# Alternating two tiles' convolution branches, and a new order in the first block, in a two-layer hybrid decoder

### What does this kernel compute?

```python
def trunk_layer(x, c, conv_prefix, attn_fn, ...):
    mod = jnp.einsum('bd,de->be', jax.nn.silu(c), w_ada) + b_ada       # (N, 6D)
    sh1, sc1, ga1, sh2, sc2, ga2 = [m[:, None, :] for m in jnp.split(mod, N_MOD, axis=-1)]
    h = rms_norm(x, g_pre1) * (1 + sc1) + sh1
    proj = jnp.einsum('bld,de->ble', h, w_in)
    b_g, c_g, xc, q, k, v, gates = jnp.split(proj, SPLITS, axis=-1)
    conv_out, conv_tail = short_conv(c_g * xc, conv_prefix, conv_w)
    y_conv = jnp.einsum('blc,cd->bld', b_g * conv_out, w_br_conv)
    attn_out, k_tail, v_tail = attn_fn(q, k, v, rel_table, sinks)
    y_attn = jnp.einsum('bla,ad->bld', attn_out, w_br_attn)
    g_conv, g_attn = jnp.split(jax.nn.sigmoid(gates), N_BRANCH, axis=-1)
    mixed = jnp.einsum('bld,de->ble', g_conv * y_conv + g_attn * y_attn, w_o)
    x = x + ga1 * rms_norm(mixed, g_post1)
    h2 = rms_norm(x, g_pre2) * (1 + sc2) + sh2
    ff = jnp.einsum('blf,fd->bld', jnp.square(jax.nn.relu(jnp.einsum('bld,df->blf', h2, w_ff1))), w_ff2)
    return x + ga2 * rms_norm(ff, g_post2), conv_tail, k_tail, v_tail
```

### What does the change do?

In each block, A's product w_br_conv no longer follows A's convolutions at once: its tiles alternate with b_g and the convolutions of B. The last squares of a norm stand at a place of their own in the plan, after the last gate or other dense step that was behind them. Dense products leave banks 0 and 1 to the scores from A's q tile 6 on. In the first block A does only two gates before B's q, k and v, and then the gates of A and B alternate; B's input, the halo's input and the convolution state are loaded later, and the halo's steps move back.

```diff
--- before.py
+++ after.py
@@ -165,17 +165,17 @@
         if nxt and c > 0:
             out.append((at["res"][c + 1], ("sq", pre) + nxt + (c - 2,)))
     if nxt:
-        out.append((at["res"][7], ("sq", pre) + nxt + (6,)))
+        out.append((at["sq"], ("sq", pre) + nxt + (6,)))
         out.append((at["pre"], ("rms", pre) + nxt))
         for c in range(0, NCH, 2):
             out.append((at["nrm"][c], ("nrm", pre) + nxt + (c,)))
     return out
 
 
-AT_WO = {"rms": 1, "res": (3, 3, 5, 5, 7, 7, 9, 9), "pre": 14, "nrm": (15, 15, 16, 16, 17, 17, 18, 18)}
-AT_FF1 = {"rms": 1, "res": (3, 3, 4, 4, 6, 6, 8, 8), "pre": 12, "nrm": (12, 12, 13, 13, 15, 15, 17, 17)}
-AT_FF2 = {"rms": 1, "res": (1, 1, 3, 3, 5, 5, 7, 7), "pre": 11, "nrm": (11, 11, 11, 11, 13, 13, 13, 13)}
-AT_GATE = {"rms": 1, "res": (3, 3, 5, 5, 6, 6, 8, 8), "pre": 12, "nrm": (12, 12, 13, 13, 15, 15, 16, 16)}
+AT_WO = {"rms": 1, "res": (3, 3, 5, 5, 7, 7, 9, 9), "sq": 11, "pre": 14, "nrm": (15, 15, 16, 16, 17, 17, 18, 18)}
+AT_FF1 = {"rms": 1, "res": (3, 3, 4, 4, 6, 6, 8, 8), "sq": 9, "pre": 12, "nrm": (12, 12, 13, 13, 15, 15, 17, 17)}
+AT_FF2 = {"rms": 1, "res": (1, 1, 3, 3, 5, 5, 7, 7), "sq": 7, "pre": 11, "nrm": (11, 11, 11, 11, 13, 13, 13, 13)}
+AT_GATE = {"rms": 1, "res": (3, 3, 5, 5, 6, 6, 8, 8), "sq": 9, "pre": 12, "nrm": (12, 12, 13, 13, 15, 15, 16, 16)}
 
 
 def woven(units, extras):
@@ -211,12 +211,19 @@
     return out
 
 
-def conv_block(t, l):
-
-    out = [("dense", t, l, "bg", 0)]
+def conv_work(a, b, l):
+
+    out = [("dense", a, l, "bg", 0)]
     for m in range(1, NCH):
-        out += [("dense", t, l, "bg", m), ("conv", t, l, m - 1)]
-    return out + [("conv", t, l, 7)] + pair(t, l, "brc", 0) + [("dense", t, l, "brc", m) for m in range(2, NCH)]
+        out += [("dense", a, l, "bg", m), ("conv", a, l, m - 1)]
+    out += [("dense", b, l, "bg", 0), ("conv", a, l, 7), ("dense", b, l, "bg", 1), ("conv", b, l, 0)]
+    for m in range(NCH):
+        out.append(("dense", a, l, "brc", m))
+        if m < 6:
+            out += [("dense", b, l, "bg", m + 2), ("conv", b, l, m + 1)]
+        elif m == 6:
+            out.append(("conv", b, l, 7))
+    return out + pair(b, l, "brc", 0) + [("dense", b, l, "brc", m) for m in range(2, NCH)]
 
 
 def attention_events(a, b, l):
@@ -257,9 +264,6 @@
     plan = [("sq", "pre1", 0, 0, c) for c in range(0, NCH, 2)] + [("rms", "pre1", 0, 0)]
     plan += [("mod", 0, "sc1"), ("mod", 0, "sh1")]
     plan += [("nrm", "pre1", 0, 0, c) for c in range(0, NCH, 2)]
-    first_b = [(9 + c // 2, ("sq", "pre1", 1, 0, c)) for c in range(0, NCH, 2)] + [(13, ("rms", "pre1", 1, 0))]
-    first_b += [(14 + c // 2, ("nrm", "pre1", 1, 0, c)) for c in range(0, NCH, 2)]
-    first_b.insert(6, (15, ("h_norm",)))
     cgxc = [(kind, m) for m in range(NCH) for kind in ("cg", "xc")]
     ff1 = [("ff1", m) for m in range(32)]
     for group in range(NTILE // 2):
@@ -271,24 +275,33 @@
 
             last = (group - 1, 1) if l == 0 else (group, 0)
 
-            for t in (a, b):
-                p = head_block(t, l, [("q", m) for m in range(6)])
+            def q_k_v(t):
                 kv = [("dense", t, l, "k", 0), ("v", t, l)]
                 if TL[t].has_s:
                     kv += [("kvout", l, 1), ("kvout", l, 2)]
-                p += [(7, kv + ([("diag", group, l)] if t == b else []))] + dense_block(t, l, [("gate", m) for m in range(12)], 8)
-                extras = []
-                if t == 1 and l == 0:
-                    extras = [(1, ("h_aff",)), (5, ("h_kv",))]
-                if t == a:
-                    extras = first_b if last[0] < 0 else norm_chain(2 * last[0] + 1, last[1], "post2", AT_GATE)
-                plan += woven(p, extras)
+                return head_block(t, l, [("q", m) for m in range(6)]) + [(7, kv)]
+
+            def gates(first, last):
+                return [("gate", m) for m in range(first, last)]
+
+            if (group, l) == (0, 0):
+
+                extras = [(7, ("sq", "pre1", b, 0, c)) for c in range(0, NCH, 2)] + [(9, ("rms", "pre1", b, 0))]
+                extras += [(9, ("nrm", "pre1", b, 0, c)) for c in range(0, NCH, 2)]
+                plan += woven(q_k_v(a) + dense_block(a, l, gates(0, 2), 8), extras)
+                plan += woven(q_k_v(b), [])
+                p = dense_block(a, l, gates(2, 6)) + dense_block(b, l, gates(0, 6), 4)
+                p += dense_block(a, l, gates(6, 12), 10) + dense_block(b, l, gates(6, 12), 16)
+                plan += woven(p, [(2, ("h_norm",)), (5, ("diag", group, l)), (5, ("h_aff",)), (9, ("h_kv",))])
+            else:
+                plan += woven(q_k_v(a) + dense_block(a, l, gates(0, 12), 8), norm_chain(2 * last[0] + 1, last[1], "post2", AT_GATE))
+                plan += woven(q_k_v(b) + dense_block(b, l, gates(0, 12), 8), [(7, ("diag", group, l))])
             plan += mods(1)
 
             plan += [("dense", a, l, "q", m) for m in (6, 7)]
             work = [("dense", a, l) + s for s in cgxc] + ([("h_u",)] if a == 0 and l == 0 else []) + [("carry", a, l)]
             work += [("dense", b, l, "q", m) for m in (6, 7)] + [("dense", b, l) + s for s in cgxc] + [("carry", b, l)]
-            work += mods(2) + conv_block(a, l) + conv_block(b, l) + mods(3)
+            work += mods(2) + conv_work(a, b, l) + mods(3)
             plan += with_attention(work, attention_events(a, b, l)) + [("kvcopy", group, l)]
 
             for t in (a, b):
@@ -589,6 +602,9 @@
 
         def dense(t, l, kind, m):
             g = TL[t]
+            if (kind, m, g.side) == ("q", 6, 0):
+
+                held["attention"] = True
             i, half = slice_of(kind, m)
             k = WINDEX["pass", g.group, l, i]
             lo = first_column(kind, t, l)
@@ -653,7 +669,8 @@
                 for c in range(NCH):
                     h_ready("pre1", t, l, c)
                     ins = mm(bank(b)[:, j * 128:(j + 1) * 128], hb[g.side][:, c, j * 128:(j + 1) * 128], wv[:, c, 128:256], c == 0, c == NCH - 1)
-            ps_full.done(ins, ("v", t, l), *([("w", k)] if g.side == 1 and not g.has_s else []))
+
+            ps_full.done(ins, ("v", t, l), *([("w", k)] if g.side == 1 and not g.has_s and (t, l) != (1, 0) else []))
             bank_of["v", t, l] = b
             emptied[b] = (v_evac, ("v", t, l))
 
@@ -700,11 +717,12 @@
             claim(b)
             k = WINDEX["pass", 0, 0, W_KV]
             wv = wview(k, 8)
+            pe.wait_ge(a_norm, "hh")
             for c in range(NCH):
                 mm(bank(b)[:, 0:128], wv[:, c, 0:128], hh[:, c, :], c == 0, c == NCH - 1)
             for c in range(NCH):
                 ins = mm(bank(b)[:, 128:256], hh[:, c, :], wv[:, c, 128:256], c == 0, c == NCH - 1)
-            ps_full.done(ins, ("h_kv",))
+            ps_full.done(ins, ("h_kv",), ("w", k))
             bank_of["h_kv"] = b
             emptied[b] = (v_evac, ("h_v",))
 
@@ -740,8 +758,6 @@
             g = TL[t]
             j, quad = g.units(l)[n]
             qv = big[g.side][:, 24 + 4 * quad:28 + 4 * quad, j * 128:(j + 1) * 128]
-            if first_unit[g.group, l] == (t, l, n):
-                held["attention"] = True
             claim(0)
             claim(1)
             pe.wait_ge(a_evac, "q", t, l, 4 * quad + 3)
@@ -1314,11 +1330,11 @@
         for half in range(2):
             load(x_here[0][half], xT[0], 0, half)
 
-        sp.wait_ge(w_here[9], 9)
+        sp.wait_ge(w_here[10], 10)
         for half in range(2):
             load(x_here[1][half], xT[1], 1, half)
+        sp.wait_ge(w_here[13 % NWSLOT], 13)
         xh_here.done(e.dma_start(out=xh, in_=xh_d), ("xh",))
-        sc_here.done(e.dma_start(out=ustl[:].rearrange("p c t -> p (c t)"), in_=sconv[0]), (0,))
 
         for s in PLAN:
             if s[0] == "kvcopy" and s[2] == 1 and s[1] < 2:
@@ -1356,6 +1372,8 @@
 
                 l = s[2]
                 sp.wait_ge(ps_full, "ff1", 2, l, 4)
+                if l == 0:
+                    sc_here.done(e.dma_start(out=ustl[:].rearrange("p c t -> p (c t)"), in_=sconv[0]), (0,))
                 cache_out.done(e.dma_start(out=ks[l], in_=ck[l][:, 8:128, :]), ("k", l))
                 cache_out.done(e.dma_start(out=vs[l], in_=cv[l][:, 8:128, :]), ("v", l))
 
```

### What does the profiler show before the change?

One profiled execution on the slowest core, in us unless ns is written; L12 is line 12 of the kernel. 1 busy time (PEld: TensorE's weight loads), 2 busy tenths in 40 slices (PEclk: granted clock), 3 DMA queues, 4 the chain that ended last, 5 costly groups with the idle time before them and its releaser, 6 DMA issues.

```text
span 2468.7 us, 44755 instructions; the slowest of 8 cores (2462.5 to 2468.7 us)
## 1 busy us (share of the span) xinstructions
PE 2392.6 (97%) x16704; PEld 1444.1 (58%) x16704; DVE 1019.6 (41%) x1975; ACT 1002.2 (41%) x1811; POOL 247.0 (10%) x470
## 2 busy tenths in 40 slices
PE   5899999999999999999999999999999999999997
PEld 4555566665667655556665556665565666555564
DVE  1256441335551436551145654043647215464512
ACT  2543442344452444453245353244435324444421
POOL 1111111111111010011010000100000101000000
PEclk9999999999999999999999999999999999999999
DMA  9775789986768854467555465775455755635561
GB/s 190 123 125 91 122 136 151 156 142 112 131 111 137 204 95 77 81 120 119 100 92 104 80 116 102 120 183 103 82 90 83 120 100 90 111 66 93 83 109 59
DMA packets 75646, 278.41 MB, mean 113 GB/s; under 512 B 8688, under 2 KB 9840, under 8 KB 75376
## 3 DMA queue, kind: packets, MB, share of 16 engines
q0 software_dynamic: 67104, 244.35, 60.4%
q1 hardware_dynamic: 8336, 31.21, 3.8%
HBM read 509.60 MB, written 14.17 MB: 212 GB/s over the span
## 4 chain that ended last, share of the span: by engine, by line
PE 88%; DVE 4%; issue 3%; ACT 2%; DMA 2%; DVEq 0%; POOL 0%; ACTq 0%; POOLq 0%
PE pall L555 88%; DMA wslot<-w_in 2%; DVE att L1003 1%; DVE hu L1003 1%; DVE big L1003 1%; DVE hu L1037 1%; DVE xT L1003 0%; ACT L877 0%; ACT big L919 0%; ACT L919 0%; ACT att L935 0%; ACT big L861 0%; ACT att L940 0%; ACT rstd L877 0%; DVEq L96 0%
## 5 line engine op out<-in xcount | busy, mean ns | idle before, releaser
L555 PE MATMUL pall<-hu,wslot 128*128 128x384 bf16 (+2 forms) x7776 | 1282.5, 323 | 15.4 <-DMA wslot<-w_in 12.5
L555 PEld LDWEIGHTS pall<-hu,wslot 128*128 128x128 bf16 x7776 | 752.6, 98 | 498.4 <-issue 47.8
L555 PE MATMUL pall<-big,wslot 128*128 128x384 bf16 (+3 forms) x5512 | 897.4, 318 | 16.9 <-DVE big L1003 14.1
L555 PEld LDWEIGHTS pall<-big,wslot 128*128 128x128 bf16 x5512 | 526.0, 98 | 347.3 <-issue 29.4
L1003 DVE TENSOR_TENSOR big<-big 128x384 bf16<-128x384 bf16 (+2 forms) x481 | 166.8, 354 | 325.7 <-ACT big L921 314.1
L921 ACT ACTIVATE big<-pall 128x384 bf16<-128x384 f32 (+1 forms) x384 | 177.9, 483 | 244.1 <-PE pall L555 242.0
L1003 DVE TENSOR_TENSOR att<-att,Etab 128x1024 bf16<-128x1024 f32 (+1 forms) x144 | 171.4, 1193 | 183.2 <-ACT att L935 183.1
L1003 DVE TENSOR_TENSOR big<-pall,big 128x384 bf16<-128x384 f32 (+1 forms) x288 | 151.8, 543 | 159.7 <-PE pall L555 125.0
L888 ACT ACTIVATE sqr<-pall 128x384 bf16<-128x384 f32 (+1 forms) x96 | 46.4, 483 | 378.3 <-PE pall L555 378.3
L1003 DVE TENSOR_TENSOR hu<-hu,rstd 128x768 f32<-128x768 f32 (+1 forms) x96 | 89.4, 931 | 237.5 <-ACT rstd L879 237.5
L1296 POOL DMA_DIRECT2D wslot<-w_ff x192 | 101.6, 530 | 846.8 <-PE pall L555 846.5
(11 more groups left out here) (90 smaller groups left out, 1074.6 us busy)
## 6 DMA issues: line engine op xcount, KB each, us to landing
wslot<-w_ff POOLq DMA_DIRECT2D x192, 512.0 KB, 10.0
wslot<-w_in POOLq DMA_DIRECT2D x150, 512.0 KB, 10.7
wslot<-w_ada POOLq DMA_DIRECT2D x48, 512.0 KB, 11.7
wslot<-w_brc POOLq DMA_DIRECT2D x24, 512.0 KB, 7.2
wslot<-w_bra POOLq DMA_DIRECT2D x24, 512.0 KB, 6.7
wslot<-w_o POOLq DMA_DIRECT2D x24, 512.0 KB, 6.4
xT<-xin SPq DMA_DIRECT2D x12, 768.0 KB, 12.3
yout<-xT SPq DMA_DIRECT2D x24, 384.0 KB, 9.9
```

The source lines that it names most:

```text
L555: return pe.e.matmul(out, lhsT=lhsT, rhs=rhs, start=start, stop=stop, **kw)
```

### What were the times without the change?

| | |
|---|---|
| time, median of 3 runs | 2470.52 us |
| profiled execution, its own time | 2470.36 us |
| span of its slowest core | 2468.7 us |
| TensorE busy (PE) | 2392.6 us, 97% |
| VectorE busy (DVE) | 1019.6 us, 41% |
| ScalarE busy (ACT) | 1002.2 us, 41% |
| HBM read and written | 509.60 and 14.17 MB, 212 GB/s over the span |
| chain that ended last, by engine | PE 88%, DVE 4%, issue 3%, ACT 2%, DMA 2% |

### What was predicted before the run?

TensorE was taken to bound the kernel, busy for 2392.6 of 2468.7 us. The terms, 9 + 2 - 3 = 8 us off 2470.5, gave about 2463 us, from 2452 to 2474, with a chance of 0.98 within 2%.

### What happened to the run time?

The edit hardly moved the run time (-0.4%).

The changed kernel takes 2462.03 us (median), against 2472.91 us for the kernel before in the same comparison: a ratio of 0.996, with a 95% interval from 0.9948 to 0.9972. That is 9.9 us less (0.004 x 2472.91), with an interval from 6.9 to 12.9 us. The profile after is of an execution of 2460.34 us. In the changed kernel all matmuls have line L568, VectorE's tensor-tensor operations L1019, the gates' sigmoids L935 and the squares of a norm L884 (before: L555, L1003, L919, L868).

What follows compares the result with a forecast made beforehand.

Steps and rivals of the forecast that it cites:

- three terms: Gains of 9 us in the convolution stretch and 2 us for q tiles' banks and later squares, less 3 us in the first block.
- the squares and the banks: Q tiles on other banks and later squares: short wait before first scores and some sub-microsecond waits go, 2 us together.
- Where the kernel is bound: Whole kernel: TensorE bounds it, only some 76 us idle can be won, and a change of order can't reach 2%, 49 us.
- The step that failed: Waits ahead of w_o in most blocks, 1.86 us each, were taken off as lying elsewhere, about 9.5 us.
- The convolution stretch: All six blocks: tile B's b_g put between should remove about 9 of 13 us of TensorE's waits.
- The banks: Q tiles on other banks: the short wait ahead of the first scores goes; counted within 2 us shared with later squares.
- The first block: B's first norm product at about 67 us, A's two gates done at 59, TensorE waiting about 8; loss of 3 us.
- The strongest way to a slower time: B's input lands late, TensorE stands 12 us more, then runs slowly; woven branch adds bank waits; about 2476 us.

### Why was the prediction right in its time, and wrong in its parts?

The prediction was 2463 us, between 2452 and 2474 us; the measured time is 2462.03 us, 9.9 us under before. The size came out by luck, since two of its three terms were mis-sized in opposite directions: 9 us were forecast for the new order of the convolution branch and 5.0 us measured with it alone, while 2 us were forecast for the squares and the banks and 6.9 and 1.2 us measured with each alone.

The main cause of the gain is the place of the last squares (ScalarE squares the residual for the next norm). With that alone in the kernel before, the time fell by 6.9 us (interval 4.5 to 9.4 us). In the kernel before, ScalarE had the squares of the last two channels ahead of the last gate's sigmoid. These squares wait for VectorE's last residual, so ScalarE stood idle for 2.02 us at 1454 us of the span with a finished gate in a bank (its matmuls ended near 1453.3 us, its sigmoid ran at 1456.95 us), and TensorE's product w_o, which needs that gate, waited 1.86 us. With the sigmoid ahead of the squares the wait is 0.35 us, in four blocks; in a fifth it went from 2.23 to 0.70 us where that part was made alone. In the changed kernel 7.9 of the 14.0 us by which TensorE's waits for VectorE's products and ScalarE's copies in big fell lay ahead of w_o.

The Trainium skill says in TensorE: Matmul & The Clock Gate (Architectural detail: the array is 16× 32×32, not 1× 128×128) that ScalarE and VectorE take their instructions strictly first in, first out. The trace agrees: the sigmoid, with its input ready from 1453.3 us on, started at 1456.95 us, behind the squares, which had waited 2.02 us and started at 1456.20 us.

Point by point:

- Where the kernel is bound: right. TensorE's busy time stayed (2392.6 and 2394.6 us), and only its idle time moved, so 2% was out of reach.
- The step that failed: the prediction set aside the waits of 1.86 us ahead of w_o, 9.5 us in all, as lying elsewhere. They were listed as waits for VectorE, and it did not follow the chain back to ScalarE's order, which the change alters. So it gave 2 us to the squares and the banks together. The squares alone measured 6.9 us, and TensorE's waits for VectorE's products fell with them from 20.1 to 12.2 us.
- The convolution stretch (b_g, the convolutions and the product w_br_conv): putting tile B's b_g behind A's convolutions was to remove 9 of 13 us of waits. With the new order alone the kernel was 5.0 us faster (2.5 to 7.4 us), and 6.1 of these 13 us were gone. The direction and the mechanism hold, the size was nearly twice too large. Some waits remain because VectorE still has attention products in line: in the changed kernel TensorE waits 1.99 us at 594 us (2.00 us before) and 0.96 us at 605 us in this stretch, while a product of 1.23 us with the exponentials runs ahead of the convolution's. At the first of the two:

```profile
592.23 1.23 DVE L1019 TENSOR_TENSOR att<-att,Etab 128x1024 bf16<-128x1024 f32 x1 [2.75 <-ACT att L951]
...
593.94 0.49 PE L568 MATMUL pall<-hu,diag 128*128 128x256 bf16 x3 [1.99 <-DVE big L1019]
```

- The banks: alone, 1.2 us faster with an interval from 3.7 us faster to 1.2 us slower, so the times show nothing. The trace shows that three waits ahead of the first scores, 2.7 us together, are gone.
- The first block: a loss of 3 us was predicted, because TensorE would end A's two gates at 59 us and wait about 8 us for B's norm. It waited 4.09 + 5.54 us from 59.9 us on, and B's first norm product came at 69.33 us (the estimate was 67 us). ScalarE's squares of the second half waited 3.73 us for B's input. The stretch from the first dense product to the first scores took 81.9 us on the slowest core, and 78.2 us when the old first block was put back into the changed kernel; over all cores it was 80.9 to 82.4 us and 74.9 to 78.2 us. So the block itself does lose time. How much of it the whole kernel pays is less sure: with the old first block the changed kernel took 2460.37 us, 1.7 us less than 2462.03 us and measured in another comparison, and the spans of the two traces, 2459.1 and 2458.8 us, don't differ.

The strongest way to a slower time that was named (B's input lands late, TensorE runs slowly after the wait, and the branch makes new waits for banks) did come about in part: B's input held TensorE up, and TensorE ran slowly after the wait. The changed kernel in stretches of 4 us (busy us and count of PE, PEld, DVE, ACT and POOL, then TensorE's granted clock as a share of full speed, DMA share, GB/s):

```profile
56.00:60.00 4.00, 3.79 (x27) 2.01 (x24) 0.56 (x1) 1.58 (x2) 0.00 (x0) 1.00 1.03 235
60.00:64.00 4.00, 0.05 (x1) 0.08 (x2) 0.00 (x0) 1.03 (x2) 0.00 (x0) 0.77 1.04 209
64.00:68.00 4.00, 1.48 (x4) 0.20 (x4) 0.00 (x0) 3.96 (x5) 0.00 (x0) 0.50 1.06 218
68.00:72.00 4.00, 0.97 (x4) 0.49 (x5) 2.56 (x4) 1.13 (x3) 0.00 (x0) 0.50 1.02 179
72.00:76.00 4.00, 4.00 (x15) 1.84 (x14) 3.38 (x7) 0.00 (x0) 0.00 (x0) 0.52 1.02 174
76.00:80.00 4.00, 4.00 (x26) 2.41 (x25) 1.10 (x3) 1.64 (x4) 1.06 (x2) 1.00 0.07 13
```

TensorE stands nearly still from 60 to 71 us, the granted clock falls to 0.50, which is the lower level of 1.2 GHz, and from 72 to 76 us it gets 15 matmuls done in 4 us, against 26 in the 4 us after it. The 56 matmuls from 71.03 us on took 11.60 us, while 56 of the same shape took 9.26 us at 90 us: 2.3 us that the list of waits does not show.

```profile
89.98 9.26 PE L568 MATMUL pall<-hu,wslot 128*128 128x384 bf16 x56
```

The new branch order made no waits that ate the gain.

What stays open: which share of the first block's loss is the later load of B's input and which the shorter stretch of A's gates in front of it. No run parted the two. It is open, too, how much of that loss the whole kernel pays.

### What carries over to other kernels?

A wait that names VectorE can be made by the order of ScalarE's list one step earlier: follow each wait back through every engine to an instruction that had its data and stood in line, before you call it untouched by a change. In a list that all engines walk in order, a step that waits for another engine's last result belongs behind steps whose inputs are already there. Moving work forward needs its input to be there too: 8.8 us of TensorE's waits for weights and the halo in the old first block became 11.3 us for B's input, B's norm and the halo.

### What did the runs show of the hardware that was not expected?

The three parts (the place of the squares, the order of the branch and the banks) were worth about the same alone as together: 6.9 + 5.0 + 1.2 us, each to within some 2.5 us, against 13.1 us (9.9 to 16.6 us) for all three. With TensorE busy for 97% of the span, no sign was seen that removed waits come back elsewhere. In the first block it was otherwise: there a lead of 2.3 us at the first scores was gone at the end of the slowest core's span.

The granted clock in the records does not show every slow stretch. In the kernel before, TensorE's weight loads came 0.32 us apart from 43.6 to 46.2 us, as they did in the changed kernel from 71 to 76 us:

```profile
43.61 0.15 PEld L555 LDWEIGHTS pall<-hu,wslot 128*128 128x128 bf16 x1 [0.17 <-issue]
43.93 0.15 PEld L555 LDWEIGHTS pall<-hu,wslot 128*128 128x128 bf16 x1 [0.17 <-issue]
```

```profile
71.62 0.15 PEld L568 LDWEIGHTS pall<-hu,wslot 128*128 128x128 bf16 x1 [0.17 <-issue]
71.94 0.15 PEld L568 LDWEIGHTS pall<-hu,wslot 128*128 128x128 bf16 x1 [0.17 <-issue]
```

The first two lines are of the kernel before, the others of the changed one. The records have a granted clock of 1.00 from 43 to 46 us before, and 0.52 from 72 to 76 us after. Why they differ is not shown. The pace of the instructions is then the safer sign.
